# Hybrid SSD / gated DeltaNet / expert block on eight cores: the delta-rule mixer on five PSUM banks, wide weight units on two, masks made by GpSimd, and norm and exponentials of the next head moved into the present one

## What was changed

1. Wide units alternate between two PSUM banks (0 and 7), so that the first item of a unit waits for the copy of the unit before the last one. The mixer has five banks instead of six and its steps are spread over them anew.
2. `G_PLAN`: no items before kk; four items behind it, three instead of two in fills 3 to 6, one instead of two in fills 9 and 10; the first narrow group goes from fill 6 to fill 7. The plan of the last head stays.
3. GpSimd makes B and PP from X, and LT from XT, a copy of the two later chunks of X transposed that ScalarE takes out of PSUM. VectorE keeps BT.
4. VectorE's reciprocal of the norms of head h+1 is cut into three parts between the state steps of head h, and KN, QN follow before the end of head h. The column sums for it move from behind fill 16 to behind fill 14.
5. ScalarE's exponentials of head h+1 follow its root in head h (behind fill 14) and wait for the state update S of head h.
6. The value transposes follow the product with B8, the taps of v stand before and after BT, KD and B2's copy.

Below stand, in this order: the table and the banks, TensorE's waits, ScalarE's exponentials and its copy XT, VectorE's reciprocal and the LT that it gives up, and GpSimd's loop over the heads behind QG.

```diff
-G_PLAN = ("11", "11", "11", "11", "11", "11", "NNNN", "11", "11", "11", "11", "NNNN", "11", "11", "NNNN", "11", "11",
+G_PLAN = ("", "", "1111", "111", "111", "111", "111", "NNNN", "11", "1", "1", "NNNN", "11", "11", "NNNN", "11", "11",
           "NNNN", "11", "11", "")
-G_SILU_AT, G_SUMS_AT, G_ROOTS_AT = 13, 16, 16
+G_SILU_AT, G_SUMS_AT, G_ROOTS_AT = 13, 14, 14
-BANK = [0 if IS_WIDE[u] else LAST_UNITS.index(u) % 2 if u in LAST_UNITS else 1 for u in range(len(UNITS))]
+BANK = [2 * (COUNT[u] % 2) if IS_WIDE[u] else LAST_UNITS.index(u) % 2 if u in LAST_UNITS else 1 for u in range(len(UNITS))]
-        PA = banks[0:2]
-        m = banks[2:8]
+        PA = banks[0:2] + banks[7:8]
+        m = banks[2:7]
+        XT = take(2, Q)
...
-                pe.wait_ge(K["bt_done"], h + 1)
+                pe.wait_ge(K["xt_used"], 2 * h + 1)
...
-                pe.wait_ge(K["lt_done"], 3 * (h + 1))
...
                 pe.wait_ge(K["t0ts_done"], 2 * (h + 1))
+                pe.wait_ge(K["lt_done"], 3 * (h + 1))
...
                 pe.wait_ge(K["s2_done"], h + 1)
+                if h + 1 < GDN_HEADS:
+                    pe.wait_ge(K["kq_root"], h + 2)
...
+            def exponentials_g(h):
                 act.wait_ge(K["rows_in"], 16 * (h + 1))
                 act.wait_ge(K["gm_done"], 2 * (h + 1))
+                if h:
+                    act.wait_ge(K["s2_done"], h)
...
+                act.wait_ge(K["xt_used"], 2 * h + 1)
+                nc.scalar.copy(XT[:, :, :], m[2][:, Q:TC].rearrange("p (c q) -> p c q", q=Q)).then_inc(K["xt_used"], 1)
...
                             norm_roots(h + 1)
+                            exponentials_g(h + 1)
...
+            def reciprocal_part(h, part):
+                dve.wait_ge(K["kq_root"], h + 1)
+                cols = slice(part * (L + OWN) // 3, (part + 1) * (L + OWN) // 3)
+                V.reciprocal(kq_rn[:, cols], kq_rn[:, cols]).then_inc(K["kq_rec"], 1)
...
-                for n in range(3):
-                    V.tensor_tensor(LT[:, n, :, :], m[0][:, Q:TC].rearrange("p (c q) -> p c q", q=Q),
-                                    bc(level[:, n:n + 1, :], [P, 2, Q]), ALU.mult).then_inc(K["lt_done"], 1)
...
+                pool.wait_ge(K["x_done"], NC * (h + 1))
+                pool.wait_ge(K["qg_done"], h + 1)
+                for n, g in enumerate(HALF):
+                    G.tensor_tensor(B[g, :, :], X[g, :, g], bc(C["same16"][g, g].unsqueeze(1), [HB, NC, HB]), ALU.mult) \
+                        .then_inc(K["b_done"], 1)
+                    pool.wait_ge(K["b_done"], 2 * h + n + 1)
+                G.tensor_tensor(PP[:, :, :], B[:, :, :], bc(ident_half.unsqueeze(1), [P, NC, HB]), ALU.add) \
+                    .then_inc(K["p1_done"], 1)
+                pool.wait_ge(K["xt_used"], 2 * (h + 1))
+                for n in range(3):
+                    G.tensor_tensor(LT[:, n, :, :], XT[:, :, :], bc(level[:, n:n + 1, :], [P, 2, Q]), ALU.mult) \
+                        .then_inc(K["lt_done"], 1)
```

More of the change, by code:

```diff
@@ L589, in mixer_g @@
                     for g in HALF:
-                        last = mm(m[3][g, at_half(c)], T[:, c, :], ident[:, g], start=True, stop=True)
+                        last = mm(m[0][g, at_half(c)], T[:, c, :], ident[:, g], start=True, stop=True)
                 last.then_inc(K["t0t_done"], 1)
@@ L623, in mixer_g @@
                 pe.wait_ge(K["s1s_done"], h + 1)
[L624 removed]
+                columns(m[3][:, 0:Q], KN[:, 1, :], S).then_inc(K["ks_done"], 1)
                 fill(11)
[L627 removed]
+                both(m[2], 2)
                 fill(12)
@@ L631, in mixer_g @@
                 for c in range(2):
-                    last = mm(m[1][HB:Q, at_half(c)], LT[:, 2, c, HB:Q], T[:, 1 + c, :], start=True, stop=True)
+                    last = mm(m[4][HB:Q, at_half(c)], LT[:, 2, c, HB:Q], T[:, 1 + c, :], start=True, stop=True)
                 last.then_inc(K["y_done"], 1)
@@ L637, in mixer_g @@
                 for c in range(2):
-                    last = mm(m[2][0:HB, at_half(c)], Y[:, c, :], TT[:, 1 + c, HB:Q], start=True, stop=True)
+                    last = mm(m[0][0:HB, at_half(c)], Y[:, c, :], TT[:, 1 + c, HB:Q], start=True, stop=True)
                 last.then_inc(K["tn_done"], 1)
@@ L661, in mixer_g @@
                 for g in HALF:
-                    mm(m[1][g, 0:OWN], S[:, g], QG, start=True, stop=False)
-                    last = mm(m[1][g, 0:OWN], VN[:, g], AT, start=False, stop=True)
+                    mm(m[4][g, 0:OWN], S[:, g], QG, start=True, stop=False)
+                    last = mm(m[4][g, 0:OWN], VN[:, g], AT, start=False, stop=True)
                 last.then_inc(K["o_done"], 1)
@@ L1262, in _ @@
             dve.wait_ge(K["colcp"], 10)
+            for part in range(3):
+                reciprocal_part(0, part)
             normed_qk(0)
```

184 lines of the change are left out of this document (89 added, 95 removed).

## The computation

```python
kb = k * beta
lm = where(strict, einsum(kb, k) * decay, 0)          # decay = exp(g_i - g_j), i >= j
tinv = triangular_solve(lm + eye, eye)                # inverse of a unit lower triangular matrix
u = tinv @ (v * beta);  w = tinv @ (kb * exp(g_cs))
qk = einsum(q, k) * decay;  qg = q * exp(g_cs);  kd = k * exp(g_end - g_cs)
def step(s, inp):                                     # scan over the chunks
    v_new = u_c - w_c @ s
    o = qg_c @ s + qk_c @ v_new
    return s * dl_c + kd_c.T @ v_new, o
```

## The kernel as it stood

| | before |
|---|---|
| median of 3 runs | 1127.86 us |
| the profiled execution's own time | 1126.57 us |
| its span, slowest core (core 2) | 1124.4 us (cores 1118.0 to 1124.4) |
| granted clock, mean of cores | 0.855 to 0.859 |
| PE busy / weight loads busy | 944.0 / 601.9 us |
| DVE / ACT / POOL busy | 490.2 / 271.0 / 97.8 us |
| HBM read | 285 MB, 254 GB/s over the span |

### One profiled run, no edit

How to read it: one execution, slowest core, us unless ns; L and a number is a source line. 1 busy time by engine, 2 the same in 40 slices (tenths; PEclk the granted TensorE clock), 3 DMA queues, 4 the chain that set the end, 5 groups by cost and what they waited for, 6 DMA issues and landing times.

```text
span 1124.4 us, 28231 instructions; the slowest of 8 cores (1118.0 to 1124.4 us)
## 1 busy us (share of the span) xinstructions
PE 944.0 (84%) x12337; PEld 601.9 (54%) x12337; DVE 490.2 (44%) x1260; ACT 271.0 (24%) x644; POOL 97.8 (9%) x138
## 2 busy tenths in 40 slices
PE   1889999999999999999999999996765767766665
PEld 1556666666666666666666767674333543222221
DVE  5355545555555545555533432321101355443433
ACT  5333333332333333333312121132000001000001
POOL 0011000000000000000000000000000033322310
PEclk9999999999999999999999999997565855555555
DMA  9987867776778776777765699999999989999996
GB/s 286 333 158 199 233 206 201 197 199 192 203 203 232 214 207 182 200 203 211 204 184 164 190 296 314 331 292 332 324 341 322 334 277 340 344 338 336 344 338 227
DMA packets 69659, 287.55 MB, mean 256 GB/s; under 512 B 7968, under 2 KB 8032, under 8 KB 61216
## 3 DMA queue, kind: packets, MB, share of 16 engines
q1 hardware_dynamic: 58896, 214.46, 61.9%
q0 software_dynamic: 10464, 71.05, 21.3%
q10 hardware_dynamic: 176, 0.23, 0.1%
HBM read 285.34 MB, written 0.36 MB: 254 GB/s over the span
## 4 chain that ended last, share of the span: by engine, by line
PE 61%; DMA 28%; ACT 5%; issue 3%; DVE 2%; SPq 0%; POOL 0%; POOLq 0%; ACTq 0%; DVEq 0%
PE ps_low L428 35%; DMA ring<-up,arena 14%; DMA ring<-w_stream 13%; PE ps_low L476 9%; PE ps_high L428 4%; PE ps_high L435 3%; PE ps_low L435 2%; ACT L920 2%; DMA arena<-const 1%; PE ps_low L811 1%; PE ps_high L576 1%; PE ps_low L535 1%; ACT arena L838 1%; PE ps_low L502 1%; ACT arena L920 1%
## 5 line engine op out<-in xcount | busy, mean ns | idle before, releaser
L428 PE MATMUL ps_low<-arena,ring 128*64 128x272 f32 x3392 | 448.9, 399 | 13.1 <-ACT arena L838 8.1
L428 PEld LDWEIGHTS ps_low<-arena,ring 128*64 128x64 f32 x3392 | 238.6, 138 | 126.1 <-ACT arena L838 20.8
L476 PE MATMUL ps_low<-ring,arena 128*32 128x128 f32 (+1 forms) x4416 | 211.8, 320 | 47.2 <-DMA ring<-w_stream 40.9
L476 PEld LDWEIGHTS ps_low<-ring,arena 128*32 128x32 f32 (+1 forms) x4416 | 143.9, 125 | 100.9 <-DMA ring<-w_stream 59.7
L1626 DVE SCALAR_TENSOR_TENSOR arena<-arena,ps_high 128x2048 f32<-128x2048 f32 x32 | 73.2, 2288 | 102.6 <-PE ps_high L804 102.6
L811 PE MATMUL ps_low<-ring,arena 128*32 128x512 f32 x256 | 61.9, 1057 | 56.5 <-DMA ring<-up,arena 54.0
L1172 DVE SCALAR_TENSOR_TENSOR arena<-arena 128x272 f32<-128x272 f32 (+1 forms) x216 | 89.5, 442 | 3.3
L1089 DVE COPY arena<-ps_low 128x128 f32<-128x128 f32 x32 | 9.3, 292 | 147.5 <-PE ps_low L502 147.4
L804 PE MATMUL ps_high<-hf_hl,token_of 64*128 64x512 f32 x128 | 66.3, 667 | 7.5 <-DVE arena L1626 7.5
L804 PEld LDWEIGHTS ps_high<-hf_hl,token_of 64*128 64x128 f32 x128 | 36.9, 318 | 63.8 <-issue 36.6
L1692 POOL DMA_INDIRECT arena<-down,arena x32 | 30.1, 940 | 447.1 <-DVE arena L1587 360.8
(11 more groups left out here) (257 smaller groups left out, 871.7 us busy)
## 6 DMA issues: line engine op xcount, KB each, us to landing
ring<-w_stream SPq DMA_DIRECT2D x402, 512.0 KB, 7.4
arena<-gcs_scratch POOLq DMA_DIRECT2D x16, 192.0 KB, 5.2
arena<-xT SPq DMA_DIRECT2D x4, 544.0 KB, 8.6
arena<-const SPq DMA_DIRECT2D x1, 1024.0 KB, 13.6
arena<-gcs_scratch POOLq DMA_DIRECT2D x1, 512.0 KB, 18.7
arena<-down,arena POOLq DMA_INDIRECT x32, 32.9
ring<-up,arena POOLq DMA_INDIRECT x32, 34.2
arena<-xT POOLq DMA_DIRECT2D x1, 256.0 KB, 10.8
```

What stands on the lines that cost most here:

```text
L428: last = mm(out[g, :], lhsT[:, g], rhs, start=start, stop=stop)
L476: last = mm(out[j * width:(j + 1) * width, 0:cols], tokens, ring[:, half % RING, at:at + cols], start=(part == 0), stop=(part == KT - 1))
```

## On the chip

Run time went down by 3.3%.

The changed kernel takes 1096.11 us (median of four runs), the kernel before 1136.2 us beside it (1127.67 to 1144.64); the ratio is 0.967, interval [0.957, 0.978]. Ratios leave out the executions in which the cores of one die ran at a lower clock, here one of 1217.24 us of the changed kernel. Run once more on another chip it took 1094.57 us against 1126.95, ratio 0.972, interval [0.970, 0.974]. The profiled execution took 1096.26 us, 30.3 less than the 1126.57 of the one that the sum of the prediction starts from. Forecast were 1100 us and 27.7 us less, in a range of 1093 to 1112.

A forecast was written before the change was run, and what follows sets the result against it. TensorE was taken to hold back the stream until near 650 us, DMA full after; 26.5 us from heads 1 to 14, 0 from head 0, 1.2 from last head and groups, 27.7 together, gave 1100 us, range 1093 to 1112.

The forecast's parts named there:

- the stream keeps the end: Rival: HBM is the bound, so GDN's gain passes to the full part of the stream; 1123 to 1130 us, chance 0.05.
- All five losses: TensorE's stops at B2, B8, value transposes, v's and next k's first items: 2.42 us a head, 2.3 counted.
- the forecast new stop: Ahead of the second step's Y, one item instead of two leaves TensorE waiting 0.45 us in every head.
- Two wide banks: At first items of v and next k, waits for ScalarE to empty the one wide bank go: 0.94 us a head.
- two banks do nothing: Rival at the units' first items: the copy was not what was waited for; 13 us less, 1113 us, chance 0.03.
- Value transposes, 0.71: Moved behind B8's product, they no longer wait for SiLU behind its table load; 0.71 us a head goes.
- Nothing in front of kk: At kk, KN is ready in time after head 0, with the reciprocal in three parts of about 0.7 us.
- Head 0, counted at nothing: In the first head, gain 2.3 - 0.45 offset by 1.83 us longer waiting for the reciprocal: 0.
- Exponentials, "I count nothing": On ScalarE, table load and six activations, 2.7 us, move to the gap after the root; cost counted as nothing.
- the price of 0.27 a meeting: On GpSimd, an operation running beside a VectorE tap takes 0.27 us longer; B then ready after 3.0 us.
- A second new wait: Rival: root or first step's Y copy late, 0.35 to 1.0 us more a head; 1105 to 1114 us, chance 0.20.
- GpSimd late: Rival: B late from GpSimd stops TensorE at B2, 2.75 us a head, 0.85 net loss; 1140 us, chance 0.04.

The follow-up runs named there:

- the two tables: Changed kernel with fills rearranged, two items ahead of the second Y; without and with separate fills for head 0: 1094.54, 1089.69 and 1093.51, 1086.90 us.
- the norm late: Changed kernel with the three reciprocal parts, KN and QN of the next head put back behind the head's output copy: 1131.11 us, ratio 1.001.
- that head's own table: Changed kernel with rearranged fills and, for head 0 only, a separate plan with four narrow quarters ahead of kk: 1093.51 and 1086.90 us, ratio 0.965.

## Afterwards

### Why the prediction was right, and where it was not

**What bounds the kernel: right.** Heads and last head gave back 30.66 us on core 2 by the last output product (595.42 to 564.76), and the span fell by 30.0. The busy part of the stream starts in the 20 us from 620 (share 0.96, 0.70 in those before), as forecast from about 622. The rival "the stream keeps the end" is excluded by this and by the two tables, which gained once more.

**The period: 2.23 us gained, 1.85 to 1.9 forecast; the sum is short in heads 1 to 14 by 31.2 - 26.5 = 4.7 us.** All five losses of the earlier trace rows went and the forecast new stop came: 0.40 us where 0.45 was said. The step that is short is the list of losses: it has five places and takes all other gaps as they are. By the starts the five places held 2.40 us before and hold 0.20 now, 0.10 of it the change of form ahead of the value transposes; less the new stop of 0.40 that is 1.8 of the 2.23. A head holds the same matmuls in both kernels, so the other 0.4 lies in the gaps that the list left out. They are many and each is below 0.15 us, among them 0.14 ahead of kk, which had stood behind a transpose and stands behind items now. The period came out better than forecast by these, and not by anything that the prediction reckoned.

**Two wide banks, 0.94 us a head: the loss went, its attribution failed.** With the new table a single bank costs 0.02; with the old table the banks are worth 0.95. The same step said of the fills only that they cover B2 and B8, and missed that moving kk between v's last and k's first item gives the copy its time by itself. The rival "two banks do nothing" was built the wrong way round: it reckoned 13 us less if the copy was not what was waited for. It was waited for, the banks do nothing here, and nothing is lost by it. In the last head and the groups 1.2 us were forecast. The last head gave 1.6 (2.1 are lost with one bank) and the groups 0.3 on cores at full clock, but 1.5 us were lost again on six cores where the clock fell behind the 1.87 us of idle time. By the medians of the cores that is 1.6 - 1.2 = 0.4.

**Value transposes, 0.71: too large as a part.** Done alone in the kernel before the move gave 0.42.

**Nothing in front of kk: right for heads 1 to 14, and it rests wholly on the norm.** VectorE has KN ready at 217.73 us, before TensorE ends its two items and starts kk at 218.94; with the norm late the change as a whole gives nothing (ratio 1.001). The three parts of the reciprocal were taken at 0.7 us each; they are 0.78, so 2.34 in place of 2.04, in time that nothing waits for.

**Head 0, counted at nothing: this step failed, it lost 2.1 us.** On core 2 it is 98.48 - 96.39 = 2.09, and the starts split it into four.

- The column sums begin at 63.68 against 62.94, 0.74 us later, before the change acts on anything. Over the cores head 0's time spreads by 2 us, and what moves it is open.
- From the column sums to kk it takes 5.14 and 5.17 us. So the idle time grew from 2.44 to 4.50 because four items left it, which now take their time elsewhere: 1.83 us, as forecast.
- The lower clock costs 1.75 us in place of 1.57. It was in the trace of before, in a stretch that the prediction did not read, but it is nearly the same loss in both kernels.
- Set against the 1.83 was a gain of 2.3 - 0.45 = 1.85, and here the step went wrong: it took the losses of a steady head for those of head 0. The 0.74 at k's first item is not in it, as its k items stood in the idle time ahead of kk. At B2 two items take 72.09 to 73.06 in the kernel before, 0.97, so no 0.56 was lost either. What was left is seen from the items behind the transposes to the output product: 24.30 us before (72.09 to 96.39), 24.58 after (73.90 to 98.48) with two items more, which are 0.91. So the gain was 0.63.

Together 0.74 + 0.03 + 1.83 + 0.18 - 0.63 = 2.15, of which 0.06 are changes of form that went.

**Exponentials, "I count nothing": right as a part of this change, wrong as a price.** They run in ScalarE's gap unseen. Left at their place they would have cost 1.33 us a head, because kk is earlier now and the copy of v stands ahead of them. The prediction asked what waits behind them in the queue and not what they wait behind.

**GpSimd: right.** Timelines of VectorE and GpSimd in the head of 188.59:

```profile
190.64 0.75 DVE L1292 SCALAR_TENSOR_TENSOR arena<-ps_low,arena 128x16 f32<-128x16 f32 x3 [1.40 <-PE ps_low L428]
...
191.47 1.27 POOL L1697 TENSOR_TENSOR arena<-arena 64x192 f32<-64x192 f32 x2 [1.53 <-DVE arena L1292]
...
193.90 0.49 DVE L1178 SCALAR_TENSOR_TENSOR arena<-arena 128x272 f32<-128x272 f32 x1
...
194.14 1.95 POOL L1704 TENSOR_TENSOR arena<-arena 128x256 f32<-128x256 f32 x3 [0.72 <-ACT arena L951]
```

kk ends by 190.39 and B at 192.74, 2.35 us later; 2.4 was worked out. B2's product comes 4.24 us after kk, as transposes and the turn stand there beside seven items. GpSimd is busy 5.65 us in this head (about 6 forecast), at a DMA share of 0.84 (0.83 forecast). No two-tensor tap of VectorE stood beside B in this head, so the price of 0.27 a meeting was not called on; a B takes 0.60 us in the mean of 32. The first LT began at 194.14, when ScalarE had copied XT (by 194.06), and inside the tap of 193.90, and the three took 0.65 each, less than the 0.72 of the earlier trace rows. The lock that the Trainium skill describes ("SBUF — State Buffer", section "SBUF: two separate sides") does not show as a longer operation there. For the time the move made no difference with the new table: with the masks on VectorE the heads are as long. At B2 the prediction named two helps, the third item and a lighter VectorE; by the rows above either would have been enough.

**The rivals.** "A second new wait" did not come: TensorE waits in steady heads for L1340 alone. "GpSimd late" did not come either. That the sum came so near is in part luck: the period gave 4.7 us more than forecast, head 0 took 2.1 and the groups' clock 1.5 that nobody had reckoned with, and these partly cancel: 27.7 forecast, 30.3 measured.

### What to carry to other kernels

A wait can have two owners: price each part of a change alone and against the others undone, since a bank and an order of fills may remove the same stop (and so may a third item and a lighter VectorE), and a move that shows nothing (norm, exponentials) may be what allows another to pay. When a step is started earlier, look on every engine at what it needs and at what stands ahead of that in its queue, not only at what comes behind. And the first pass of a loop needs its own reckoning: which of the steady stops exist in it at all, and which work stood there in idle time and cost nothing.

### What the runs showed of the hardware

- TensorE's granted clock went to its lower level behind idle times of 2.44 and 4.50 us in head 0, and of 3.49 with that head's own table. Behind one of 1.8 us it did so in 2 to 5 of 14 heads of one kernel and not in the others. Behind one of 1.87 us in the last SSD group it did so on six cores of the changed kernel, on three when it ran on another chip, and on none of the kernel before. The same instructions then cost 1.5 to 1.8 us more, each time.
- An idle time that is read off the modelled ends is too small: 0.23 us in that column was 0.40 by the starts, and 0.47 was 0.73.
- On GpSimd, in the changed kernel, a product of 192 float32 columns took 0.60 us on 64 partitions as on 128, one of 256 columns 0.67 and a difference of 384 columns 0.96 (0.88 in the kernel before).
- A reciprocal of 304 columns took VectorE 2.04 us, and 3 x 0.78 cut in three.
